# A mixture-of-experts router rearranged: token gather in fp32, row scaling on ScalarE, counts before totals, half of the transposes inside W_O

## The diff under test

The low part of the rows (`xg_lo`) and the separate copy (`xg_hi`) go. ScalarE now scales `xn` in place, GpSimd's scaling of `xn` is dropped, and the gather multiplies fp32 rows by an fp32 `take`, 16 matmuls instead of 32. The counts are finished and signalled before the totals, which go to another bank with a signal of their own. The maximum of the logits is taken after the selection. The first eight transposes of `x` for the router are issued in the middle of W_O's last unit, with their part of the `hT` split ahead of the second add; the other eight stand after the first half of the router's matmuls. The matmuls of `keep_busy` are 512 columns of fp32 wide instead of 128: two, one, and one more after the gather, where there were nine and three. Semaphore declarations are left out of the diff.

```diff
--- before.py
+++ after.py
@@ -151,10 +151,9 @@
         ff = sb("ff", [P, 512])
         aT_hi = sb("aT_hi", [P, 512], F32R)
         aT_lo = sb("aT_lo", [P, 512], F32R)
-        xg_hi = sb("xg_hi", [P, TT, D], F32R)
-        xg_lo = sb("xg_lo", [P, TT, D], F32R)
-        last_aT_hi, last_aT_lo = xg_hi[:, 0, 0:512], xg_lo[:, 0, 0:512]
-        take = sb("take", [P, TT, SLOTS], F32R)
+        last_aT_hi = sb("last_aT_hi", [P, 512], F32R)
+        last_aT_lo = sb("last_aT_lo", [P, 512], F32R)
+        take = sb("take", [P, TT, SLOTS])
         put = sb("put", [P, SEQ], F32R)
 
         cst = sb("cst", [P, C_WIDTH])
@@ -270,6 +269,7 @@
         ffn_gain = strip[:, 0:4, :].rearrange("p a b -> p (a b)")
         final_gain = strip[:, 4:8, :].rearrange("p a b -> p (a b)")
 
+        spare = qk[:, 8:16, :].rearrange("p (t a) b -> p t (a b)", t=TT)
         one_row = qk[:, 0:4, :].rearrange("p a b -> p (a b)")
         y_own = v[:, 0, :]
         y_back = qk[:].rearrange("p (j t a) b -> p j t (a b)", j=2, t=TT)
@@ -468,10 +468,7 @@
                                    ).then_inc(gain_ok, 1)
             power(6)
 
-            pool.wait_ge(xg_lo_ok, 2)
-            pool.tensor_tensor(xn[:], xn[:], rstd[:, 0:TT].unsqueeze(2).broadcast_to([P, TT, D]), ALU.mult
-                               ).then_inc(scaled_ok, 1)
-            pool.wait_ge(scaled_ok, 1)
+            pool.wait_ge(xg_ok, 2)
             pool.wait_ge(row_ok, 1)
             for j in range(2):
                 for t in range(TT):
@@ -508,14 +505,14 @@
             def square_rows(t):
 
                 act.wait_ge(ld_x[t], 16)
-                act.activation(xg_hi[:, t, :], x[:, t, :], ACT.Square, accum_out=ss[:, t:t + 1]).then_inc(sq_ok, 1)
+                act.activation(spare[:, t, :], x[:, t, :], ACT.Square, accum_out=ss[:, t:t + 1]).then_inc(sq_ok, 1)
 
             def squares(n, half):
 
                 act.wait_ge(x_ok, 2 * n - 1 + half)
                 cols = slice(half * 512, half * 512 + 512)
                 for t in range(TT):
-                    act.activation(xg_hi[:, t, cols], x[:, t, cols], ACT.Square,
+                    act.activation(spare[:, t, cols], x[:, t, cols], ACT.Square,
                                    accum_out=ss[:, 2 * half + t:2 * half + t + 1]).then_inc(sq_ok, 1)
 
             def hT_high(n, gain, tiles=range(KT)):
@@ -659,8 +656,9 @@
             hi(At(U_WO1 + 3))
             hi(At(U_MOE))
             hi(At(U_MOE + 1))
+            hT_high(5, lambda k: gcol[:, 24 + k:25 + k], range(KT // 2))
             squares(3, 0)
-            hT_high(5, lambda k: gcol[:, 24 + k:25 + k])
+            hT_high(5, lambda k: gcol[:, 24 + k:25 + k], range(KT // 2, KT))
             squares(3, 1)
 
             act.wait_ge(root_ok, 6)
@@ -668,8 +666,8 @@
                 act.wait_ge(gain_ok, half + 1)
                 cols = slice(half * 512, half * 512 + 512)
                 for t in range(TT):
-                    last = act.activation(xg_hi[:, t, cols], xn[:, t, cols], ACT.Copy, scale=rstd[:, t:t + 1])
-                last.then_inc(xg_hi_ok, 1)
+                    last = act.activation(xn[:, t, cols], xn[:, t, cols], ACT.Copy, scale=rstd[:, t:t + 1])
+                last.then_inc(xg_ok, 1)
 
             act.wait_ge(top_ok, 1)
             for t in range(TT):
@@ -834,7 +832,7 @@
 
                 pe.wait_ge(hT_lo_ok, KT * n + k + 1)
 
-            def gemm_rows(at, k0, k_tiles, bank, lhs, first, last_k, fresh=None):
+            def gemm_rows(at, k0, k_tiles, bank, lhs, first, last_k, fresh=None, turn=False):
 
 
                 h, l = unit(at, k_tiles)
@@ -844,6 +842,8 @@
                     for t in range(TT):
                         mm = mm3(ps[:, bank(t), :], lhs(hT_hi, k0 + k, t), lhs(hT_lo, k0 + k, t),
                                  h[:, k, :], l[:, k, :], first and k == 0, last_k and k == k_tiles - 1)
+                    if turn and k == 1:
+                        transpose_input(5, range(KT // 2))
                 mm.then_inc(units_used, 1)
                 return mm
 
@@ -983,7 +983,7 @@
                 for kh in range(2):
                     for half in range(2):
                         gemm_rows(at + (2 * kh + half), 4 * kh, 4, lambda t: 2 + 2 * half + t, tok, kh == 0, kh == 1,
-                                  n if half == 0 else None)
+                                  n if half == 0 else None, layer == 1 and kh == 1 and half == 1)
                         if kh == 0 and half == 0:
                             if layer == 0:
                                 pe.wait_ge(xn_ok, 2)
@@ -1054,17 +1054,18 @@
             qkv(1, At(U_QKV1))
             attention(1)
             w_o(1, At(U_WO1))
-            transpose_input(5)
 
             def keep_busy(n):
 
                 for i in range(n):
-                    pe.matmul(ps[:, 7, 0:P], ones, ones, start=True, stop=True)
+                    pe.matmul(ps[:, 7, :], ones, cst[:, C_FLIP:C_FLIP + 512], start=True, stop=True)
 
             pe.wait_ge(rout_lo_ok, 1)
             for k in range(KT):
+                if k == KT // 2:
+                    transpose_input(5, range(KT // 2, KT))
                 wait_hT(5, k)
-                mm = mm3(ps[0:N_EXPERTS, 4, 0:SEQ], rout_hi[:, k, :], rout_lo[:, k, :], hT_hi[:, k, :], hT_lo[:, k, :],
+                mm = mm3(ps[0:N_EXPERTS, 2, 0:SEQ], rout_hi[:, k, :], rout_lo[:, k, :], hT_hi[:, k, :], hT_lo[:, k, :],
                          k == 0, k == KT - 1)
             mm.then_inc(lgT_mm, 1)
             pe.wait_ge(lgT_ok, 1)
@@ -1072,16 +1073,16 @@
                 last = pe.transpose(ps[:, 5, 32 + t * N_EXPERTS:32 + (t + 1) * N_EXPERTS], lgT[:, t * P:(t + 1) * P],
                                     cst[0:N_EXPERTS, 0:N_EXPERTS])
             last.then_inc(lg_mm, 1)
-            keep_busy(9)
+            keep_busy(2)
 
             pe.wait_ge(sel_ok, 1)
             before = cst[:, C_BEFORE:C_BEFORE + P]
             pe.matmul(ps[:, 5, 0:8], before, sel[:, 0, :], start=True, stop=True)
-            pe.matmul(ps[:, 5, 8:16], ones, sel[:, 0, :], start=True, stop=False)
-            pe.matmul(ps[:, 5, 8:16], before, sel[:, 1, :], start=False, stop=True)
-            pe.matmul(ps[:, 5, 16:24], ones, sel[:, 0, :], start=True, stop=False)
-            pe.matmul(ps[:, 5, 16:24], ones, sel[:, 1, :], start=False, stop=True).then_inc(cnt_mm, 1)
-            keep_busy(3)
+            pe.matmul(ps[:, 5, 8:16], before, sel[:, 1, :], start=True, stop=False)
+            pe.matmul(ps[:, 5, 8:16], ones, sel[:, 0, :], start=False, stop=True).then_inc(cnt_mm, 1)
+            pe.matmul(ps[:, 4, 16:24], ones, sel[:, 0, :], start=True, stop=False)
+            pe.matmul(ps[:, 4, 16:24], ones, sel[:, 1, :], start=False, stop=True).then_inc(tot_mm, 1)
+            keep_busy(1)
 
             def gather_rows(g):
 
@@ -1099,13 +1100,12 @@
                 pe.wait_ge(take_ok, taken)
                 for half in range(2):
                     if fresh:
-                        pe.wait_ge(xg_lo_ok, half + 1)
+                        pe.wait_ge(xg_ok, half + 1)
                     for k in range(4 * half, 4 * half + 4):
                         o = ps[:, 5 + half, (k % 4) * SLOTS:(k % 4 + 1) * SLOTS]
                         for t in range(TT):
-                            for part, src in enumerate((xg_hi, xg_lo)):
-                                last = pe.matmul(o, src[:, t, k * P:(k + 1) * P], take[:, t, :],
-                                                 start=(t == 0 and part == 0), stop=(t == TT - 1 and part == 1))
+                            last = pe.matmul(o, xn[:, t, k * P:(k + 1) * P], take[:, t, :],
+                                             start=t == 0, stop=t == TT - 1)
                     last.then_inc(ga_mm, 1)
 
             def gate_or_up(at, bank, g=None, side=0):
@@ -1175,7 +1175,7 @@
 
             def put_transpose():
                 for t in range(TT):
-                    last = pe.transpose(ps[:, 2, t * P:(t + 1) * P], take[:, t, :].bitcast(F32), ident)
+                    last = pe.transpose(ps[:, 2, t * P:(t + 1) * P], take[:, t, :], ident)
                 last.then_inc(put_mm, 1)
 
             def chunks(blk):
@@ -1541,8 +1542,9 @@
             lo(At(U_MOE))
             add_half(0, 2, units_used, At(U_WO1 + 2).count())
             lo(At(U_MOE + 1))
+            hT_low(5, lambda k: gcol[:, 24 + k:25 + k], range(KT // 2))
             add_half(1, 4, units_used, At(U_WO1 + 3).count())
-            hT_low(5, lambda k: gcol[:, 24 + k:25 + k])
+            hT_low(5, lambda k: gcol[:, 24 + k:25 + k], range(KT // 2, KT))
             norm(3)
 
             def take_tokens(n_pass, e):
@@ -1555,14 +1557,13 @@
 
 
             dve.wait_ge(lgT_mm, 1)
-            dve.tensor_copy(lgT[:], ps[0:N_EXPERTS, 4, 0:SEQ]).then_inc(lgT_ok, 1)
+            dve.tensor_copy(lgT[:], ps[0:N_EXPERTS, 2, 0:SEQ]).then_inc(lgT_ok, 1)
             dve.wait_ge(root_ok, 6)
             dve.wait_ge(lg_mm, 1)
             for t in range(TT):
```

(22 more changed lines are left out.)

## The program it belongs to

```python
def moe_swiglu(h, router, w_gate_up, w_down):          # h: (1, 256, 1024), 8 experts, FF_EXPERT = 3584
    hf = h.reshape(-1, D)
    logits = (hf @ router).astype(jnp.float32)
    top_vals, top_idx = lax.top_k(logits, TOP_K)       # TOP_K = 2
    gates = jax.nn.softmax(top_vals, axis=-1)
    combine = jnp.sum(jax.nn.one_hot(top_idx, N_EXPERTS, dtype=jnp.float32) * gates[..., None], axis=1)
    y = jnp.zeros_like(hf)
    for e in range(N_EXPERTS):
        y = y + combine[:, e:e + 1] * swiglu(hf, w_gate_up[e], w_down[e])
    return y.reshape(B, S, D)

# in reference(), second layer
x = x + chunk_attention(rmsnorm(x, attn_norm[1]), ...)   # ends with @ w_o
x = x + moe_swiglu(rmsnorm(x, ffn_norm[1]), ...)
return rmsnorm(x, final_norm)
```

## Where the time went without the edit

| what | value |
|---|---|
| median of three runs | 1439.93 us |
| the profiled execution: its own time, its span | 1437.22 us, 1435.2 us |
| PE, VectorE, ScalarE busy, share of the span | 97%, 79%, 66% |
| 520 to 1400 us: PE busy of 880.00 us; granted clock; DMA | 879.93 us; 1.00; 383 GB/s |
| 450 to 457 us: PE busy of 7 us; granted clock | 6.17 us; 1.00 |
| last matmul of W_O starts; L828, first 8 transposes of x | 451.03 us; 451.03 us, take 1.03 us |
| L1290, weight split on VectorE ahead of the second add | 448.02 us, takes 3.91 us |
| L1452, second add of W_O to x | 451.86 us, takes 1.21 us |
| L1361, 8 low parts of hT on VectorE | from 452.99 us, busy 3.36 us |
| L518, last square sums on ScalarE | from 455.26 us to 456.60 us |
| L1562, logits scaled by the row factor | 457.92 us |
| L1586, low part of the rows, four passes on VectorE | 745 to 750 ns each, 460.4 to 463.8 us |

### One profiled run, no edit

One profiled execution on the slowest core, in us unless ns is written; L12 is line 12 of the kernel. 1 busy time (PEld: TensorE's weight loads), 2 busy tenths in 40 slices (PEclk: granted clock), 3 DMA queues, 4 the chain that ended last, 5 costly groups with the idle time before them and its releaser, 6 DMA issues.

```text
span 1435.2 us, 18960 instructions
## 1 busy us (share of the span) xinstructions
PE 1396.0 (97%) x6622; PEld 1158.8 (81%) x6622; DVE 1129.9 (79%) x944; ACT 940.5 (66%) x868; POOL 61.3 (4%) x74
## 2 busy tenths in 40 slices
PE   9979999999989999999999999999999999999996
PEld 7858788878878788888888888888888888888885
DVE  6657544547557788888888888988888888888897
ACT  5366434344385577777777777777777777777774
POOL 2001000000012200000000000000000000001000
PEclk9989999999999899999999999999999999999999
DMA  9906677754524699999999999999999999999993
GB/s 353 381 6 205 230 238 246 265 178 171 178 87 149 239 396 394 385 396 375 372 386 386 374 379 394 370 372 395 376 371 384 390 362 393 394 361 388 396 395 123
DMA packets 200702, 453.32 MB, mean 316 GB/s; under 512 B 7553, under 2 KB 30274, under 8 KB 200658
## 3 DMA queue, kind: packets, MB, share of 16 engines
q1 hardware_dynamic: 193280, 426.27, 81.4%
q0 software_dynamic: 7168, 26.38, 4.8%
q10 hardware_dynamic: 210, 0.08, 0.0%
HBM read 432.26 MB, written 20.45 MB: 315 GB/s over the span
## 4 chain that ended last, share of the span: by engine, by line
PE 72%; issue 16%; DVE 2%; ACT 2%; POOL 1%; DMA 0%; POOLq 0%; DVEq 0%; ACTq 0%
PE ps L804 22%; PE ps L806 22%; PE ps L805 22%; PE ps L910 2%; PE ps L1128 1%; PE ps L911 1%; DVE w_lo L1290 1%; POOL qk L488 1%; DMA y_rows<-v 0%; PE ps L1092 0%; PE ps L1021 0%; ACT s L559 0%; PE ps L828 0%; PE ps L962 0%; ACT w_hi L506 0%
## 5 line engine op out<-in xcount | busy, mean ns | idle before, releaser
L1290 DVE TENSOR_TENSOR w_lo<-raw,w_hi 128x2048 fp32r<-128x2048 f32 x399 | 909.7, 2294 | 186.2 <-ACT w_hi L506 185.2
L506 ACT ACTIVATE w_hi<-raw 128x2048 fp32r<-128x2048 f32 x399 | 765.0, 1921 | 286.0 <-PE ps L806 229.5
L804 PE MATMUL ps<-w_hi,hT 128*128 128x512 f32 x1200 | 475.7, 396 | 3.8 <-DVE hT L1611 2.6
L806 PE MATMUL ps<-w_hi,hT 128*128 128x512 f32 x1200 | 468.8, 391 | 0.0
L805 PE MATMUL ps<-w_lo,hT 128*128 128x512 f32 x1200 | 467.8, 390 | 0.0
L804 PEld LDWEIGHTS ps<-w_hi,hT 128*128 128x128 f32 x1200 | 225.8, 188 | 50.1 <-DVE hT L1611 2.8
L806 PEld LDWEIGHTS ps<-w_hi,hT 128*128 128x128 f32 x1200 | 225.5, 188 | 48.3
L805 PEld LDWEIGHTS ps<-w_lo,hT 128*128 128x128 f32 x1200 | 226.0, 188 | 44.7
L804 PE MATMUL ps<-w_hi,aT_hi 128*128 128x512 f32 x528 | 205.8, 390 | 1.5 <-DVE aT_lo L1508 1.4
L806 PE MATMUL ps<-w_hi,aT_lo 128*128 128x512 f32 x528 | 205.5, 389 | 0.0
L805 PE MATMUL ps<-w_lo,aT_hi 128*128 128x512 f32 x528 | 205.4, 389 | 0.0
(11 more groups left out here) (201 smaller groups left out, 755.4 us busy)
## 6 DMA issues: line engine op xcount, KB each, us to landing
raw<-in_moe_w_gate_up SPq DMA_DIRECT2D x224, 1024.0 KB, 8.1
raw<-in_moe_w_down SPq DMA_DIRECT2D x112, 1024.0 KB, 7.4
raw<-in_dense_w_gate_up SPq DMA_DIRECT2D x22, 1024.0 KB, 6.3
raw<-in_chunk_w_qkv SPq DMA_DIRECT2D x12, 1024.0 KB, 5.1
raw<-in_diff_w_qkv SPq DMA_DIRECT2D x11, 1024.0 KB, 19.5
raw<-in_dense_w_down SPq DMA_DIRECT2D x11, 1024.0 KB, 4.9
y_rows<-qk POOLq DMA_DIRECT2D x9, 512.0 KB, 6.9
raw<-in_diff_w_o SPq DMA_DIRECT2D x4, 1024.0 KB, 15.2
```

Source lines behind the costliest of these rows:

```text
L506: act.activation(w_hi[:, at.split, :], raw[:, at.raw, :], ACT.Copy).then_inc(hi_ready, 1)
L804: pe.matmul(o, hi_a, hi_b, start=start, stop=False)
L806: return pe.matmul(o, lo_a, hi_b, start=False, stop=stop)
L1290: dve.tensor_tensor(w_lo[:, at.split, :], raw[:, at.raw, :], w_hi[:, at.split, :].bitcast(F32), ALU.subtract).then_inc(lo_ready, 1)
```

## A guess before measuring

TensorE is busy 879.93 of 880.00 us from 520 us, so only the first gate matmul's start moves the end. Gate 2.4 us earlier, 1.4 us more if the clock holds; sum given 3.5 us less: 1436.4 us, range 1433.8 to 1440.8 us.

## Measured

About level: a run takes 0.31% less time than it did.

The changed kernel takes 1434.4 us (median of 7 runs, 1432.2 to 1438.71) against 1439.44 us for the kernel before, timed beside it (7 runs). The ratio is 0.9969, with a 95% interval of 0.9957 to 0.9982: 2.6 to 6.2 us less of 1439.44 us. The profiled execution has a span of 1432.6 us, 2.6 us less than before. Its own time is 1434.38 us, at the median; that of the kernel before is 1437.22 us, 2.2 us under its median.

A forecast was written before the change was run, and what follows sets the result against it.

The forecast's parts named there:

- its two terms, 2.4 us and 1.4 us: Between W_O and the first expert: first gate matmul 2.4 us earlier; 1.4 us more if the clock holds.
- The front: Router up to the logits: four low parts of hT (1.7 us) delay second add and logits about 1.6 us.
- The gather: Starts at about 463.6 instead of 462.53 us; 16 fp32 matmuls take about 3.9 us, ending at 467.5 us.
- The first gate matmul: After the gather's end, weight split, high and low part allow it at about 468.7 us, 2.4 us earlier.
- The clock: Gather and first seven gate matmuls: clock more likely than not holds, TensorE being busier ahead; 1.4 us more saved.
- The way to the other side: Clock falls before the gather: gather 7 us, filling matmul 1.7 us, gate at 472.5 us, total 1441.5 us; slower 0.07.

## Looking back

### Why the prediction was right in its sum, and wrong about the clock

The measured 1434.4 us lies in the range given (1433.8 to 1440.8 us), 2 us below the 1436.4 us forecast, and the way was right: 0.31% less, where over 0.2% less had been given a chance of 0.54. The forecast took 3.5 us off the stretch between W_O (the attention's output projection) and the first expert; its two terms, 2.4 us and 1.4 us, add up to 3.8 us, and it gave no reason for the 0.3 us. The traces show 3.76 us less there. The timed difference is 5.0 us between the medians with an interval of 2.6 to 6.2 us, and what it has above 3.76 us is not told apart from the spread of the runs.

**Main cause.** The kernel went from 1439.44 us to 1434.4 us mainly because GpSimd's scaling went. It scaled the 128x2048 rows in 3.60 us beside the router and held VectorE's small two-operand product for 3.52 us, where it needs 0.17 us; behind that product stood the weight split that the first gate matmul waited for. Leaving out this scaling alone from the kernel before (the rows of the later experts then stay unscaled) brought the first gate matmul from 25.09 us to 21.74 us after the first add of W_O, 3.35 us, the first expert's first Silu 3.08 us, and the kernel to a ratio of 0.9981 (0.9971 to 0.9991). Putting a product of the same size back into the changed kernel delayed the first gate matmul by 1.59 us and the first Silu by 3.21 us, 1.62 us of it by a lower clock.

The whole change, to the first gate matmul, comes apart like this: 3.35 us less by GpSimd's product, 0.62 us less by all that is left with the transposes in their old place (21.12 against 21.74 us), and 1.54 us more by the transposes inside W_O; the sum is the 2.43 us measured. To the first Silu it is 3.08 us less, 2.24 us less and 1.56 us more, 3.76 us in sum; of the 2.24 us, 1.62 us is the clock that held in the gate matmuls. The parts hold in this order: in the changed kernel GpSimd's product costs the gate matmul 1.59 us and not 3.35 us. The 0.62 us is small although 2.82 us of VectorE's work (the low part of the rows) went, because the weight split then waits for ScalarE's copy of the same unit, which ends 18.07 us after the first add in both of these kernels. In the changed kernel the copy ends 19.61 us after it, and ScalarE has no idle time in the 6.25 us ahead of that: it scales the rows (2.56 us), takes the exponentials (0.47 us), loads a table (1.28 us) and copies (1.89 us). That is now the path to the experts; no run changed its order.

**The front.** The forecast said that the first four low parts of hT would push the second add and the logits 1.6 us back. Measured: 1.54 us for the second add and 1.45 us for the logits. With the transposes put back behind W_O, the logits came 11.92 us after the first add instead of 13.36 us, and the first gate matmul 1.54 us sooner. This part works against the rest.

**The gather.** Its start was forecast 1.1 us later and its duration 3.9 us. It started 1.04 us later (17.56 against 16.52 us after the first add), so counts first, maximum later and no low part ahead of the counts gave back 0.41 us of the front's 1.45 us where 0.6 us had been forecast, and it took 3.73 us. At full clock the old gather, with 32 fp32r matmuls, takes 3.8 us (in the profile of the kernel before with only the filling widened), so the fp32 form saves no time by its length.

**The first gate matmul.** Forecast 2.4 us earlier, measured 2.43 us, but not by the path in the forecast, which reckoned from the gather's end: the agreement is in part luck. With only the filling widened in the kernel before, the gather was 2.2 us shorter and the gate matmul stayed at 25.09 us. In the changed kernel the first half of the gather had been copied by ScalarE at 467.25 us, and its low part, which the first gate matmul needs, then waited on VectorE for the weight split, until 469.03 us. The gather and the filling behind it ended 0.51 us before the gate matmul started. So the two paths lay half a microsecond apart, and the split's was the later one.

**The clock.** This is the step that failed. Its size was right, 1.4 us forecast and 1.33 us measured between first gate matmul and Silu, but the reason given for it was wrong. The forecast expected the clock to hold since TensorE was kept busier ahead of the gather. It was not: in the 10 us ahead of the gather it was busy 8.44 us before the change (452.53 to 462.53 us) and 7.54 us after it (454.66 to 464.66 us). With the old narrow filling put back into the changed kernel (matmuls of 128 columns instead of 512) the clock held just as well and the first Silu came after 28.43 instead of 28.45 us; it held too with all transposes back behind W_O. With the wide filling put into the kernel before, the time did not move (0.9996), and with GpSimd's scaling also gone the clock fell in the gather in spite of it.

What the profiles show instead: in all four kernels that gather in 32 fp32r matmuls (the kernel before, with the wide filling, without GpSimd's scaling, and with both) the granted clock fell, within the gather, behind it, or in the first gate matmuls, and in the three that gather in fp32 and have no GpSimd product beside it, it stayed at 1.00. With the fp32 gather and GpSimd's product it fell once TensorE had waited 2.09 us ahead of the gate. The wait ahead of the gate alone does not sort them: TensorE waited 1.43 us there in the old kernel without the scaling, and the clock fell, and 1.55 us in the changed kernel with narrow filling, and it held. So the fp32 gather, with a wait of 1.55 us or less behind it, goes with the held clock. That it causes it is not shown: these are single profiles of each kernel, no run changed the form of the gather alone, and the two kernels with the old gather and the wide filling did the same work up to the gather (busy 8.35 and 8.34 us in the 10 us ahead of it), yet in one the clock fell half a microsecond into it and in the other it held to its end. Why the clock held in the changed kernel stays open. The Trainium skill, "TensorE: Matmul & The Clock Gate", section "What's actually happening", says that the number of matmuls at the lower clock at the start of a kernel differs from run to run of the same kernel. The traces here show such a difference in the middle of one: between 420 and 440 us the granted clock was 0.91 in the changed kernel and 1.00 in the same kernel with narrow filling, which differs from it only in the router behind.

**The way to the other side.** It put the gate matmul at 472.5 us and the kernel at 1441.5 us, outside the range that was given. It needed the clock to have fallen by the start of the gather, and it did so in none of the profiles. Nearest to it comes the kernel before without the scaling and with wide filling, where the clock fell half a microsecond into the gather: its gather took 6.63 us and the filling matmul behind it 2.02 us, where the forecast had put 7 us and 1.7 us, and its first gate matmul came 2.23 us later than with the narrow filling (23.97 against 21.74 us).

### What to carry to other kernels

When a tiny operation of an engine takes twenty times what its neighbours of the same size take, look at what runs beside it before anything else: here one GpSimd product, whose result was first read 14.94 us after its end, cost the critical path 3.35 us. Work moved up into a stretch where an engine looks idle still stands ahead of something in that engine's order; the four low parts of hT moved ahead of the second add cost 1.5 us, to fill a gap of 0.83 us on TensorE, while VectorE was the engine waited for, and TensorE then waited 0.61 and 1.01 us at two other places. A clock that held in one profile is no proof for the filler that was added with it: take the filler out and profile again.

### What the runs showed of the hardware that was not expected

- While GpSimd read and wrote SBUF for 3.60 us, VectorE's operations with one operand kept their 0.17 us, and those with two waited for its end (3.15 us and 3.52 us). The wait shows as busy time of the VectorE operation. The same stands, in every profile, ahead of the second add: a weight split takes 3.88 to 3.92 us there beside a GpSimd product of about 2.4 us, and 2.29 us in the median; the change left this one in, and no run took it away.
- A gather of 16 fp32 matmuls (32 rows of the trace, about 0.11 us apart) took 3.73 us; 32 fp32r matmuls of the same shape, 0.11 us apart, take 3.8 us at the same clock.
- The granted clock fell to its lower level (0.53 between 462 and 464 us) within a chain of fp32r matmuls of 128 columns that had no wait in it, half a microsecond after the first of them and 0.17 us of waiting behind filling matmuls of 512 columns; in the profile of another kernel with the same filling and the same gather it held throughout the gather and was down after a wait of 3.87 us behind it.
